# The router's columns as the weights of the logits' matmuls, two token tiles streamed at once

### What is the reference?

```python
y, yc = _diff_mixer(h, hc, a_w_qkv[j], a_w_o[j], ...)       # ends with rmsnorm(o, subln_g) @ w_o
x = x + g1 * y
h2 = _modulate(_rmsnorm(x, norm2_g[i]), sh2, sc2).reshape(b * s, d)
...                                                          # the same for the context tokens
f = _hier_moe(tokens, moe_router_g[i], moe_router_g_b[i], moe_router_e[i], moe_router_e_b[i], ...)

def _hier_moe(t, wr_g, br_g, wr_e, br_e, ...):
    lg = (t @ wr_g).astype(jnp.float32) + br_g               # 4 groups
    g = jnp.argmax(lg, axis=-1)
    le = ((t @ wr_e).astype(jnp.float32) + br_e)...          # 32 experts
    ...                                                      # top 2 of 8 in the group
```

### Which lines change?

The router's columns become the weights of the logits' matmuls, and the transposed tiles of a pair are streamed, 256 columns at once, so that the result is 36 rows of 256 tokens. ScalarE copies these rows to SBUF, and TensorE turns each 128 tokens back into a tile of 128 x 36 by a transpose. Rows and turned logits share one PSUM bank. VectorE adds the bias to the two tiles of a pair one after the other, and the last two pairs are read after the last norm. TensorE's order: the first two pairs stand between the halves of products of tiles 3 and 5, their transposes behind the second half; the last pair stands at the end. ScalarE waits for the pair before it writes over the transposed tiles.

```diff
--- before.py
+++ after.py
@@ -1659,7 +1659,11 @@
             h_tile = ph.sb("h_tile", [P, 2, KD, P])
             wr = ph.sb("wr", [P, KD, NG + NE])
             bias = ph.sb("bias", [P, NG + NE])
-            lg = ph.ps("lg", [P, NG + NE])
+            lg_bank = ph.ps("lg", [P, NCHUNK])
+            n_lg = NG + NE
+            lg = lambda i: lg_bank[:, i % 2 * n_lg:(i % 2 + 1) * n_lg]
+            turned_lg = lg_bank[0:n_lg, P:3 * P]
+            lg_rows = ph.sb("lg_rows", [n_lg, 2 * P])
         early = ready.get("early") if ready else None
         if early:
             four = lambda b: early["banks"][b][:].rearrange("p (q n) -> p q n", q=4)
@@ -1670,7 +1674,8 @@
             n_tp = [ph.ps(f"n_tp{i}", [P, 4, P]) for i in range(2)]
             acc = [ph.ps(f"acc{i}", [P, NCHUNK]) for i in range(3)]
         names = ("weights_summed tokens_summed vec_in g_in sq_done summed std_done eps_done o_done tp_done tp_read mm_done added n_vec_in "
-                 "n_sq_done n_std_done h_done n_tp_done n_tp_read lg_done lg_read mul_done add_turned step")
+                 "n_sq_done n_std_done h_done n_tp_done n_tp_read lg_done lg_read mul_done add_turned step "
+                 "pair_done pair_read")
         s = {x: ph.sem(x) for x in names.split()}
         stored = [ph.sem(f"stored{i}") for i in range(2)]
         block = ph.block()
@@ -1760,7 +1765,7 @@
                     act.wait_ge(s["n_tp_done"], 2 * i + half + 1)
                     if router:
                         if i >= 2:
-                            act.wait_ge(s["lg_done"], i - 1)
+                            act.wait_ge(s["pair_done"], i // 2)
                         dst = h_tile[:, i % 2, 4 * half:4 * half + 4, :]
                     else:
                         dst = h_t(half, i)
@@ -1773,6 +1778,12 @@
                 act.wait_ge(s["n_sq_done"], i + 1)
                 nc.scalar.activation(n_std[:, i:i + 1], n_ss[:, i:i + 1], ACT.Sqrt, scale=1.0 / D,
                                      bias=eps[:]).then_inc(s["n_std_done"], 1)
+
+            def read_pair(j):
+                act.wait_ge(s["pair_done"], j + 1)
+                if j:
+                    act.wait_ge(s["lg_done"], 2 * j)
+                nc.scalar.copy(lg_rows[:], turned_lg).then_inc(s["pair_read"], 1)
 
             act.wait_ge(s["eps_done"], 1)
             if gain is not None:
@@ -1784,6 +1795,8 @@
                 square_slices(2)
                 root_slices(2)
             for i in range(nt + 1):
+                if router and i >= 3 and i % 2:
+                    read_pair((i - 3) // 2)
                 if i + 1 < nt and gain is not None:
                     copy_o(i + 1)
                 if i >= 1:
@@ -1792,6 +1805,8 @@
                     square_and_root(i)
                     square_slices(i + 3)
                     root_slices(i + 3)
+            if router:
+                read_pair(nt // 2 - 1)
 
         @block.vector
         def _(dve):
@@ -1826,8 +1841,9 @@
 
             def add_products(i):
                 for c in range(2):
-                    if c == 1 and i >= 2 and router:
-                        read_logits(i - 2)
+                    if c == 1 and i >= 4 and i % 2 == 0 and router:
+                        read_logits(i - 4)
+                        read_logits(i - 3)
                     if c == 1 and i == nt - 1 and early:
                         sum_late_tokens()
                     j = 2 * i + c
@@ -1887,8 +1903,8 @@
                     v.tensor_tensor(out, out, add_by_k[side(t)][:, cols], ALU.add).then_inc(s["h_done"], 1)
 
             def read_logits(i):
-                dve.wait_ge(s["lg_done"], i + 1)
-                v.tensor_tensor(logits[:, i, :], lg[:], bias[:], ALU.add).then_inc(s["lg_read"], 1)
+                dve.wait_ge(s["lg_done"], 2 * (i // 2 + 1))
+                v.tensor_tensor(logits[:, i, :], lg(i), bias[:], ALU.add).then_inc(s["lg_read"], 1)
 
             for i in range(3):
                 scale_slices(i)
@@ -1908,8 +1924,8 @@
                 if early and i in (1, 2):
                     sum_weights(i - 1)
             if router:
-                read_logits(nt - 2)
-                read_logits(nt - 1)
+                for i in range(nt - 4, nt):
+                    read_logits(i)
 
         @block.tensor
         def _(pe):
@@ -1950,17 +1966,24 @@
                                                  e["ident"][:])
                     tr.then_inc(s["n_tp_done"], 1)
 
-            def route_tile(i):
-                if i == 0:
+            def route_pair(j):
+                if j == 0:
                     pe.wait_ge(s["n_vec_in"], 16 * n_norm)
                 else:
-                    pe.wait_ge(s["lg_read"], i)
+                    pe.wait_ge(s["pair_read"], j)
+                    pe.wait_ge(s["lg_read"], 2 * j)
                 for k in range(KD):
                     if k % 4 == 0:
-                        pe.wait_ge(s["n_tp_read"], 2 * i + 1 + k // 4)
-                    mm = nc.tensor.matmul(lg[:], h_tile[:, i % 2, k, :], wr[:, k, :],
+                        pe.wait_ge(s["n_tp_read"], 4 * j + 3 + k // 4)
+                    mm = nc.tensor.matmul(turned_lg, wr[:, k, :], h_tile[:, 0:2, k, :],
                                           start=(k == 0), stop=(k == KD - 1))
-                mm.then_inc(s["lg_done"], 1)
+                mm.then_inc(s["pair_done"], 1)
+
+            def turn_logits(j):
+                pe.wait_ge(s["pair_read"], j + 1)
+                for b in range(2):
+                    nc.tensor.transpose(lg(b), lg_rows[:, b * P:(b + 1) * P],
+                                        e["ident"][0:n_lg, 0:n_lg]).then_inc(s["lg_done"], 1)
 
             def early_products():
                 pe.wait_ge(s["weights_summed"], 4)
@@ -1980,12 +2003,14 @@
             for i in range(nt + 1):
                 if i < nt:
                     products(i, 0)
-                if i >= 2 and router:
-                    route_tile(i - 2)
+                if i >= 3 and i % 2 and router:
+                    route_pair((i - 3) // 2)
                 if early and i == nt - 1:
                     turn_h(i - 1)
                 if i < nt:
                     products(i, 1)
+                if i >= 3 and i % 2 and router:
+                    turn_logits((i - 3) // 2)
                 if i + 1 < nt and gain is not None:
                     turn_o(i + 1)
                 if early and i == nt - 1:
@@ -1999,7 +2024,8 @@
                 if i >= 1:
                     turn_h(i - 1)
             if router:
-                route_tile(nt - 1)
+                route_pair(nt // 2 - 1)
+                turn_logits(nt // 2 - 1)
 
 
 def max_extra(nt):
```

### What does the profiler show before the change?

How to read it: one execution, slowest core, us unless ns; L and a number is a source line. 1 busy time by engine, 2 the same in 40 slices (tenths; PEclk the granted TensorE clock), 3 DMA queues, 4 the chain that set the end, 5 groups by cost and what they waited for, 6 DMA issues and landing times. The chain is left out here.

```text
span 2584.8 us, 32741 instructions
## 1 busy us (share of the span) xinstructions
PE 2338.8 (90%) x12835; PEld 1389.4 (54%) x12835; DVE 1248.3 (48%) x2522; ACT 570.4 (22%) x1353; POOL 171.2 (7%) x269
## 2 busy tenths in 40 slices
PE   7999998989987777799998997788699999999999
PEld 4456666555543443445666553343344775888444
DVE  2377788754222222566655322222346754545665
ACT  4000487211000000115541100000122562111000
POOL 0000000002111111000001111111100000000000
PEclk9999999999999999999998999999999999999999
DMA  8673600449999999814019999999840203232643
GB/s 309 265 274 147 257 6 1 183 181 395 424 425 425 425 426 424 335 69 150 1 46 378 425 424 425 424 426 425 359 181 0 78 18 106 66 98 69 219 168 130
DMA packets 133381, 619.47 MB, mean 240 GB/s; under 512 B 21248, under 2 KB 48296, under 8 KB 103528
## 3 DMA queue, kind: packets, MB, share of 16 engines
q1 hardware_dynamic: 122664, 596.30, 58.0%
q0 software_dynamic: 10560, 21.01, 2.1%
HBM read 600.40 MB, written 30.47 MB: 244 GB/s over the span
## 5 line engine op out<-in xcount | busy, mean ns | idle before, releaser
L2473 PE MATMUL moe_gate<-moe_wg,moe_xg_t 128*64 128x256 f32 x1984 | 238.0, 390 | 48.5 <-DMA moe_wg<-in_moe_w_gate 46.9
L2473 PE MATMUL moe_up<-moe_wu,moe_xg_t 128*64 128x256 f32 x1984 | 239.3, 392 | 45.2 <-DMA moe_wu<-in_moe_w_up 45.2
L2519 PE MATMUL moe_down<-moe_wd,moe_hid_t 128*64 128x512 f32 x1024 | 235.5, 601 | 44.3 <-DMA moe_wd<-in_moe_w_down 30.6
L2473 PEld LDWEIGHTS moe_gate<-moe_wg,moe_xg_t 128*64 128x64 f32 x1984 | 145.8, 134 | 157.6 <-DMA moe_wg<-in_moe_w_gate 80.9
L2473 PEld LDWEIGHTS moe_up<-moe_wu,moe_xg_t 128*64 128x64 f32 x1984 | 147.1, 135 | 133.0 <-DMA moe_wu<-in_moe_w_up 63.7
L3951 PE MATMUL c_bank<-m_h,mlp_w 128*128 128x256 f32 x896 | 194.0, 379 | 0.3 <-PEq L132 0.3
L2704 DVE COPY moe_y<-moe_down 128x512 f32<-128x512 f32 x62 | 42.9, 692 | 308.6 <-PE moe_down L2519 308.6
L3951 PEld LDWEIGHTS c_bank<-m_h,mlp_w 128*128 128x128 f32 x896 | 170.1, 190 | 24.1 <-issue 1.1
L2519 PEld LDWEIGHTS moe_down<-moe_wd,moe_hid_t 128*64 128x64 f32 x1024 | 73.8, 137 | 161.9 <-issue 123.4
L2567 ACT ACTIVATE moe_sig<-moe_gate 128x256 f32<-128x256 f32 x64 | 24.6, 384 | 534.5 <-PE moe_gate L2473 534.5
L2691 DVE TENSOR_SCALAR moe_sig<-moe_sig 128x256 f32<-128x256 f32 x62 | 18.5, 298 | 254.7 <-ACT moe_sig L2567 254.7
(11 more groups left out here) (625 smaller groups left out, 3713.5 us busy)
## 6 DMA issues: line engine op xcount, KB each, us to landing
moe_wg<-in_moe_w_gate SPq DMA_DIRECT2D x64, 2048.0 KB, 42.3
moe_wu<-in_moe_w_up SPq DMA_DIRECT2D x64, 2048.0 KB, 42.4
moe_wd<-in_moe_w_down SPq DMA_DIRECT2D x64, 2048.0 KB, 42.3
qkv_mod_w<-in_mod_w SPq DMA_DIRECT2D x42, 1024.0 KB, 6.2
mlp_w<-in_w_down SPq DMA_DIRECT2D x44, 512.0 KB, 5.8
mlp_w<-in_w_up SPq DMA_DIRECT2D x16, 1024.0 KB, 7.9
qkv_w<-in_a_w_qkv SPq DMA_DIRECT2D x12, 1024.0 KB, 9.2
m_h<-in_w_down SPq DMA_DIRECT2D x20, 512.0 KB, 6.2
```

What stands on the lines that cost most here:

```text
L2473: mm = nc.tensor.matmul(acc[b][halves[f], 0:HF], x_t[:, k, c, :], w[:, c, k, :].rearrange("p (q f j) -> p f q j", f=2, j=2)[:, f], start=( ...
L2519: mm = nc.tensor.matmul(down[b][halves[c], :], hid_t[:, k, h, :], wd[z][:, 2 * h + k, c * NCHUNK:(c + 1) * NCHUNK], start=(k, h) == (0, 0) ...
```

### What were the times without the change?

| | us |
|---|---|
| time, median of 3 | 2587.32 |
| lowest and highest | 2581.04, 2589.11 |
| the profiled execution: its time | 2586.67 |
| the profiled execution: its span | 2584.8 |
| TensorE busy (matmuls) | 2338.8 |
| VectorE busy | 1248.3 |
| ScalarE busy | 570.4 |

### Faster or slower?

Run time stayed within half a per cent, up by 0.25%.

| | before | changed |
|---|---|---|
| median of 12 executions each, us | 2586.56 | 2591.27 |
| lowest and highest, us | 2581.04, 2589.11 | 2588.83, 2596.89 |
| the profiled execution: its time, us | 2586.67 | 2589.19 |
| the profiled execution: its span, us | 2584.8 | 2587.3 |

The ratio to before is 1.0025, 95% interval 1.0017 to 1.0033. The kernel is slower: by 4.7 us by the medians, by 4.4 to 8.5 us by the interval. The profiled execution of the changed kernel was one of its quickest, so its span tells what a row costs and not what the median does.

The account below looks back on a forecast made before the run. The prediction took TensorE's own time as the bound until the last products, then a chain through all engines: +2.4 - 0.6 = +1.8 us on 2587.3, or 2589.1 us, range 2583.5 to 2593.5.

Parts of the forecast that it names:

- TensorE sets the pace up to the last products: Around the change, TensorE is busy for all 11 us from 537 to 548, so its own time counts until the last products.
- The early pairs save 0.2 to 0.9 us, say 0.6: Ahead of the last products, four tiles' logits done as two pairs save 0.2 to 0.9 us, say 0.6.
- the gaps expected in favour of the change: At TensorE's change of weights: with these gaps a pair saves some 0.4 us instead of 0.1.
- The end loses 2.4 us: Behind the last products: whole pair's matmuls +1.5 us, ScalarE copy 0.4, two transposes 0.3, second add 0.2: +2.4 in all.
- The second add: At the stage's end, a further add for the pair's other tile, counted at 0.2 us.
- Nothing behind the stage takes the delay back: Behind the stage's end, DVE, ScalarE and the loads all wait for that end; nothing recovers its 2.4 us.
- The sum, +1.8 us: Whole kernel: +2.4 us at the end minus 0.6 ahead gives +1.8 on 2587.3, or 2589.1 us, which is 0.07%.

### Why was the prediction right in its direction, and where its sum went wrong?

The measured slowdown comes first of all from the output projection's own length: from tile 2's products to the start of the stage that chooses the experts it takes 3.67 us more, in two traces of the changed kernel that agree to 0.01 us. 1.10 us of it come from the two early pairs, 2.57 us lie behind the last tile's transposes. Each half made alone gave its part: with only the early pairs changed the last norm's final addition came 1.11 us later, and with only the last pair changed the end took 4.25 us more, 1.69 of them from a lower granted clock in that execution, so 2.56 without it.

The direction was right and the mechanism mostly so, but the forecast of +1.8 us is half of what the stage alone gives. That the measured 2591.27 us lies in the stated range, 2583.5 to 2593.5, owes to its width of 10 us and not to the sum. The forecast also started from a median of three, 2587.3 us, 0.7 above that of twelve.

- **TensorE sets the pace up to the last products.** Held. In the 11 us from 537 to 548 it is busy throughout at the full clock, before and after, and the pairs' extra time came out at the stage's end.
- **The early pairs save 0.2 to 0.9 us, say 0.6.** This step failed, sign included: they cost 1.1. (Its own count, 0.1 to 0.4 us for each of two pairs, gives 0.2 to 0.8.) Several terms were off. Two tiles' logits were charged with the printed length of their groups, 1.87 to 1.92 us each, though the end of a group is modelled and overlaps the next; by starts one costs 1.78, and the gaps expected in favour of the change were not there. The pair's 16 matmuls were put at 3.46 us and take 3.57. And the halves of products beside a pair take 0.30 us more, which had no term. A pair costs 4.11 us, two tiles 3.56. The second pair's transposes stand behind the last products and count all the same: they hold up ScalarE's copies of tile 4, and with them the squares of the last norm, by 0.26 us.
- **The end loses 2.4 us.** Right in mechanism and nearly in size: 2.57. The matmuls gave +1.8 rather than +1.5, since they take 3.64 us rather than 3.46 and start 0.1 us later behind the transposes; the copy with its wait and the transposes gave 0.76 where 0.7 was counted. The second add, counted at 0.2, cost nothing: from the first add to the next stage's start it was 0.64 us before and 0.63 changed.
- **Nothing behind the stage takes the delay back.** Held. With the last tile's matmuls merely done three times in the kernel before, the whole time rose by 2.6 to 7.2 us; in its trace the stage's end came 5.91 us late and the last expert of layer 0 was 6.05 us late.
- **The sum, +1.8 us.** Low. The stage alone is +3.67, and the whole is more than that: two comparisons give +4.4 to +8.5 and +4.4 to +9.0 us. So at least 0.7 us, and by the medians 1 to 3, lie outside what the stage's rows show, if the one trace of the kernel before stands for its executions.

That rest is not settled. Up to the last expert of layer 0 it does not show as a rule: two traces of the change are 4.63 and 3.56 us late there, with 3.67 and 3.66 at the stage's end. Behind it the traces can't place it, since the stretch from that expert to the first of layer 1 took 363.0 to 367.1 us in eight traces, in no order that follows the edits.

One candidate has been seen: in two of five traces with the pair at the stage's end the granted clock fell to 0.50 there, and the pair's matmuls took 5.33 and 4.75 us instead of 3.64. But it also fell at 561.1 and 566.1 us in two kernels that end with a single tile. In the kernel before it fell at 566.8, just behind the stage's end: 20 fillers (transposes of the identity that only keep TensorE busy) took 4.04 us there instead of 2.37, and the first matmuls of the choice of experts came 6.54 us after the first filler, in the changed kernel 6.55. So a fall that costs nothing behind a short end may cost more where the end is longer, which is argued and not shown. And filling TensorE's pauses ahead of the pair moved the median by 0.7 us, less than the comparison can tell. The Trainium skill ("TensorE: Matmul & The Clock Gate", section "What's actually happening") says that the point at which the clock changes varies from run to run of the same kernel. The traces agree: the changed kernel had its 36 fillers ahead of the experts at 6.99 us in one execution and 4.12 in another.

A second candidate, that these fillers at the lower clock delay what follows, found no support: with 12 of them instead of 36 the kernel was as slow as the change, ratio 1.0024, though there the clock fell during the first expert's matmuls instead. The halves, made alone, cost +0.5 and +2.0 us by the medians, less together than the whole, but each with an interval of over 2 us to either side, so this does not contradict it either.

### What carries over to other kernels?

Swapping weights and moving data pays only where the loads that it shortens cost more than the columns that it streams: with 36 columns a tile's 16 matmuls cost 1.78 us, and two tiles streamed at once cost 3.57 before any turning back. Batching the last items of a loop puts the whole batch, and each step that only the batch needs, behind the last input; leave the last item alone, or single. For differences of a few tenths of a microsecond count from start to start, since the group's length that the timeline prints holds the modelled end of its last matmul.

### What did the runs show of the hardware?

- The granted clock can fall to 0.50 within a run of dense matmuls: in the kernel with the last tile's matmuls done three times it was 1.00 up to 566.1 us, with 2.7 us of these matmuls done and a pause of 0.7 us ahead of the transposes before them, and then 0.50 for the rest: the steps from start to start went from 0.112 to 0.213 us.
- The stage at the full clock is repeatable to 0.1 us (82.29, 82.28 and, with more fillers, 82.34), while the executions' whole times spread over 8 to 9 us. A trace's rows can settle a term of a microsecond; the median of a dozen executions of this kernel can't.
- A matmul with 36 columns of weights and 256 moving ones goes at the pace of one with 128 columns of weights: 0.216 us from start to start within a pair, beside 194.0 us for 896 of the others, 0.217 each. With the change to and from the products beside it a pair's 16 take 3.57 us.
